# Gathers and scatters of a routed expert layer, issued in smaller pieces between the expert weight tiles

### What does this kernel compute?

```python
def hierarchical_moe(h, w_rg, b_rg, w_re, b_re, w_g, w_u, w_d):
    ...
    out = jnp.zeros_like(t)
    for gi in range(N_EXPERT_GROUPS):
        sl = slice(gi * EXPERTS_PER_GROUP, (gi + 1) * EXPERTS_PER_GROUP)
        act = jax.nn.silu(jnp.einsum("td,edh->teh", t, w_g[sl])) * jnp.einsum("td,edh->teh", t, w_u[sl])
        out = out + jnp.einsum("teh,ehd->td", act * combine[:, sl, None], w_d[sl])
    return out.reshape(b, s, d)
```

### What was edited?

The gather of a turn, two events of eight matmuls with one ScalarE copy of 512 columns each, becomes four events of four matmuls with one copy of 256 columns each; the third copy goes to VectorE and the others stay with ScalarE. The scatter's three parts, issued one behind the other after `V`, are spread over the turn. The order of the weight tiles changes in one place: the first down tile comes ahead of the fifth gate/up tile, and the stream in HBM is laid out in that order too. `V` moves ahead of the fourth gate/up tile. The semaphore counts follow. No matmul is added or removed.

```diff
--- before.py
+++ after.py
@@ -87,7 +87,7 @@
     return out + [("d", n - 1)]
 
 
-GU_D = [("gu", 0), ("gu", 1), ("gu", 2), ("gu", 3), ("gu", 4), ("d", 0), ("d", 1), ("gu", 5), ("gu", 6), ("d", 2),
+GU_D = [("gu", 0), ("gu", 1), ("gu", 2), ("gu", 3), ("d", 0), ("gu", 4), ("d", 1), ("gu", 5), ("gu", 6), ("d", 2),
         ("gu", 7), ("d", 3)]
 
 
@@ -122,30 +122,39 @@
         event("gu", p, 1)
         if d:
             event("T", p - 1, 0)
+        if scatter:
+            event("S", p - 2, 0)
         event("gu", p, 2)
         if p == 0:
             event("rest", 0, 2)
+        event("V", p, 0)
         event("gu", p, 3)
-        event("V", p, 0)
-        if scatter:
-            for j in range(3):
-                event("S", p - 2, j)
-        event("gu", p, 4)
         if d:
             event("d", p - 1, 0)
-            event("d", p - 1, 1)
         if gather:
             event("G", p, 0)
+        event("gu", p, 4)
+        if gather:
+            event("G", p, 1)
+        if d:
+            event("d", p - 1, 1)
         event("gu", p, 5)
+        if scatter:
+            event("S", p - 2, 1)
         event("gu", p, 6)
+        if gather:
+            event("G", p, 2)
+        if scatter:
+            event("S", p - 2, 2)
         if d:
             event("d", p - 1, 2)
-        if gather:
-            event("G", p, 1)
         event("gu", p, 7)
         event("A", p, 0)
         if d:
             event("d", p - 1, 3)
+        if gather:
+            event("G", p, 3)
+        if d:
             event("Y", p - 1, 0)
             event("Y", p - 1, 1)
     for c in range(DC):
@@ -167,8 +176,8 @@
         event("S", PAIRS - 1, j)
 
 
-G_ALL = DC + 2 * (PAIRS - 2)
-G_ACT_ALL, G_DVE_ALL = DC // 2 + 2 * (PAIRS - 2), DC // 2
+G_ACT = {0: 1, 1: 2, 3: 3}
+G_ACT_ALL, G_DVE_ALL = DC // 2 + 3 * (PAIRS - 2), DC // 2 + PAIRS - 2
 S_PART = ((0, 3), (3, 6), (6, 8))
 CHOSEN = (0, 1, 2, 5)
 S_LAST = [(PAIRS - 2, DC // 2 - 1)] + [(PAIRS - 1, m) for m in (1, 3, 5)]
@@ -607,8 +616,8 @@
 
         def gather_read(eng, l, p):
 
-            eng.wait_ge(s("g_high"), G_ACT_ALL * l + DC // 2 + 2 * p)
-            eng.wait_ge(s("g_copy"), G_DVE_ALL * (l + 1))
+            eng.wait_ge(s("g_high"), G_ACT_ALL * l + DC // 2 + 3 * p)
+            eng.wait_ge(s("g_copy"), G_DVE_ALL * l + DC // 2 + p)
 
         def spare_units(eng, unit):
 
@@ -1385,20 +1394,19 @@
                 tok_hi = hhi[:, :, :].rearrange("p c t -> p (c t)")
                 tok_lo = hlo[:, :, :].rearrange("p c t -> p (c t)")
 
-                def gather(bank, c, sel, at=0):
+                def gather(bank, c, sel):
                     for j, tok in enumerate((tok_hi, tok_lo)):
                         for q in range(QT):
-                            mm = pe.matmul(work[bank][:, at:at + T], tok[:, q * D + c * P:q * D + (c + 1) * P],
+                            mm = pe.matmul(work[bank][:, 0:T], tok[:, q * D + c * P:q * D + (c + 1) * P],
                                            sel(q), start=(j + q == 0), stop=(j + q == 2), skip_group_check=True)
-                    return mm
+                    mm.then_inc(s("g_mm"), 1)
 
                 def event(what, p, k):
                     if what == "first":
                         if k >= 4:
                             done = s("g_high") if k % 2 == 0 else s("g_copy")
                             pe.wait_ge(done, (G_ACT_ALL, G_DVE_ALL)[k % 2] * l + (k - 4) // 2 + 1)
-                        gather(k % 4, k, lambda q: select[:, q, 0:2, :].rearrange("p n t -> p (n t)")
-                               ).then_inc(s("g_mm"), 1)
+                        gather(k % 4, k, lambda q: select[:, q, 0:2, :].rearrange("p n t -> p (n t)"))
                     elif what == "V":
                         if p == 0:
                             pe.wait_ge(s("g_copy"), G_DVE_ALL * l + DC // 2)
@@ -1418,13 +1426,12 @@
                         if k == 0:
                             pe.wait_ge(s("selectT_ready"), base + p + 1)
                             pe.wait_ge(s("wslot_read"), 2 * (base + p + 1))
+                        elif k == 3:
+                            pe.wait_ge(s("g_copy"), G_DVE_ALL * l + DC // 2 + p + 1)
                         else:
-                            pe.wait_ge(s("g_high"), G_ACT_ALL * l + DC // 2 + 2 * p + 1)
+                            pe.wait_ge(s("g_high"), G_ACT_ALL * l + DC // 2 + 3 * p + k)
                         n = 2 * (p // 2 + 1)
-                        for j in range(2):
-                            mm = gather(1, 4 * (p % 2) + 2 * k + j,
-                                        lambda q: select[:, q, n:n + 2, :].rearrange("p n t -> p (n t)"), j * T)
-                        mm.then_inc(s("g_mm"), 1)
+                        gather(1, 4 * (p % 2) + k, lambda q: select[:, q, n:n + 2, :].rearrange("p n t -> p (n t)"))
                     elif what == "gu":
                         if k == 0 and p % 2 == 0:
                             gather_read(pe, l, p)
@@ -1442,7 +1449,7 @@
                         pe.wait_ge(s("mprod"), base + p + 1)
                         pe.wait_ge(s("act_turned"), base + p)
                         if p < PAIRS - 2:
-                            pe.wait_ge(s("g_high"), G_ACT_ALL * l + DC // 2 + 2 * (p + 1))
+                            pe.wait_ge(s("g_high"), G_ACT_ALL * l + DC // 2 + 3 * (p + 1))
                         else:
                             pe.wait_ge(s("selectT_ready"), base + p + 1)
                             pe.wait_ge(s("wslot_read"), 2 * (base + p + 1))
@@ -1888,16 +1895,15 @@
 
                 def event(what, p, k):
                     if what == "first" and k % 2 == 0:
-                        act.wait_ge(s("g_mm"), G_ALL * l + k + 1)
+                        act.wait_ge(s("g_mm"), DC * FOURS * l + k + 1)
                         act.activation(xg[:, 0, k, :], work[k % 4][:, 0:T], ACT.Copy).then_inc(s("g_high"), 1)
                     elif what == "V":
                         act.wait_ge(s("selectT_mm"), base + p + 1)
                         act.activation(selectT[:, p, :], work[1][:, 0:T], ACT.Copy).then_inc(s("selectT_ready"), 1)
-                    elif what == "G":
-                        act.wait_ge(s("g_mm"), G_ALL * l + DC + 2 * p + k + 1)
-                        c = 4 * (p % 2) + 2 * k
-                        act.activation(xg[:, (p // 2 + 1) % 2, c:c + 2, :].rearrange("p c t -> p (c t)"), work[1][:, :],
-                                       ACT.Copy).then_inc(s("g_high"), 1)
+                    elif what == "G" and k in G_ACT:
+                        act.wait_ge(s("g_mm"), DC * FOURS * l + DC + 4 * p + k + 1)
+                        act.activation(xg[:, (p // 2 + 1) % 2, 4 * (p % 2) + k, :], work[1][:, 0:T], ACT.Copy
+                                       ).then_inc(s("g_high"), 1)
                     elif what == "A":
                         act.wait_ge(s("pe_tile"), moe_tile(l, "gu", p, 7) + 1)
                         act.activation(pair_a[:, 0, :], work[0][:, 0:T], ACT.Silu).then_inc(s("msilu"), 1)
@@ -2665,7 +2671,7 @@
 
                 def event(what, p, k):
                     if what == "first" and k % 2 == 1:
-                        dve.wait_ge(s("g_mm"), G_ALL * l + k + 1)
+                        dve.wait_ge(s("g_mm"), DC * FOURS * l + k + 1)
                         dve.tensor_copy(xg[:, 0, k, :], work[k % 4][:, 0:T]).then_inc(s("g_copy"), 1)
                     elif what == "rest":
                         for q in range(QT):
@@ -2678,6 +2684,10 @@
                             rows = slice(64 * j, 64 * j + 64)
                             dve.tensor_reduce(rt[rows, 576 + p:577 + p], spread(work[1][rows, T + j:T + j + 1], (2,), (2,)), X_AXIS, ALU.add
                                               ).then_inc(s("wslot_read"), 1)
+                    elif what == "G" and k not in G_ACT:
+                        dve.wait_ge(s("g_mm"), DC * FOURS * l + DC + 4 * p + k + 1)
+                        dve.tensor_copy(xg[:, (p // 2 + 1) % 2, 4 * (p % 2) + k, :], work[1][:, 0:T]
+                                        ).then_inc(s("g_copy"), 1)
                     elif what == "A":
                         dve.wait_ge(s("msilu"), base + p + 1)
                         dve.tensor_tensor(pair_b[:, 0, :], work[0][:, T:2 * T], pair_a[:, 0, :], ALU.mult
```

### What does the profiler show before the change?

The page is one execution under the profiler, slowest core; times in us unless marked ns, Lnnn a source line. Parts: engine busy times, 40 slices in busy tenths (PEclk is TensorE's granted clock), DMA queues, the critical chain, the costliest instruction groups (busy, mean ns, idle before and its releaser), DMA issues.

```text
span 1741.9 us, 29053 instructions
## 1 busy us (share of the span) xinstructions
PE 1664.6 (96%) x11265; PEld 1330.7 (76%) x11275; DVE 940.1 (54%) x1662; ACT 628.3 (36%) x1020; POOL 3.7 (0%) x9
## 2 busy tenths in 40 slices
PE   9999999999989999999998989999999898999998
PEld 8999999899878989999897854444469795444444
DVE  6888868753453768888697531111149764111112
ACT  5543456223355443344514422212242343122122
POOL 0000000000000000000000000000000000000000
PEclk8999999898899999999899999999989999999998
DMA  8998735113333459888244559999934364999993
GB/s 333 364 353 307 270 122 182 61 49 110 127 107 130 160 188 334 309 308 294 74 145 155 220 183 393 377 385 384 380 145 156 109 222 174 375 387 379 384 386 145
DMA packets 115806, 420.95 MB, mean 242 GB/s; under 512 B 12945, under 2 KB 13089, under 8 KB 115569
## 3 DMA queue, kind: packets, MB, share of 16 engines
q1 hardware_dynamic: 114624, 414.19, 65.0%
q0 software_dynamic: 1072, 5.21, 0.9%
HBM read 416.73 MB, written 2.62 MB: 241 GB/s over the span
## 4 chain that ended last, share of the span: by engine, by line
PE 76%; DVE 15%; ACT 5%; issue 3%; DMA 0%; SPq 0%; DVEq 0%; ACTq 0%
PE work L821 19%; PE work L1437 14%; PE acc L821 11%; DVE yconv L2468 6%; PE work L1462 5%; PE work L913 5%; PE work L1391 4%; PE acc L1473 3%; PE work L781 2%; ACT whi L1497 2%; PE work L856 2%; DVE wlo L1940 2%; PE work L898 1%; PE work L791 1%; PE work L764 1%
## 5 line engine op out<-in xcount | busy, mean ns | idle before, releaser
L1940 DVE TENSOR_TENSOR wlo<-raw,whi 128x1024 fp32r<-128x1024 f32 x264 | 321.4, 1223 | 190.5 <-ACT whi L1497 190.2
L1497 ACT ACTIVATE whi<-raw 128x1024 fp32r<-128x1024 f32 x264 | 277.1, 1056 | 283.9 <-PE work L821 188.9
L821 PE MATMUL work<-hhi,whi 128*128 128x256 f32 x1024 | 293.7, 287 | 1.7 <-DVE hlo L1968 0.8
L821 PE MATMUL work<-hlo,whi 128*128 128x256 f32 x1024 | 291.9, 285 | 0.0
L821 PE MATMUL work<-hhi,wlo 128*128 128x256 f32 x1024 | 291.8, 285 | 0.0
L821 PEld LDWEIGHTS work<-hhi,whi 128*128 128x128 f32 x1024 | 198.8, 194 | 3.8 <-DVE wlo L1940 2.5
L821 PEld LDWEIGHTS work<-hlo,whi 128*128 128x128 f32 x1024 | 198.8, 194 | 0.1
L821 PEld LDWEIGHTS work<-hhi,wlo 128*128 128x128 f32 x1024 | 198.6, 194 | 0.0
L2683 DVE TENSOR_TENSOR pair_b<-work,pair_a 128x256 f32<-128x256 f32 x32 | 13.6, 425 | 308.5 <-ACT pair_a L1903 308.5
L1437 PE MATMUL work<-over_splits,xg 128*64 128x512 f32 x480 | 120.8, 607 | 5.9 <-DVE pair_b L2683 5.4
L2046 DVE SCALAR_TENSOR_TENSOR ada_tiles<-ada_tiles,c_act 128x1024 f32<-128x1024 f32 x96 | 116.3, 1219 | 1.5 <-DMA ada_tiles<-ada_d 1.5
(11 more groups left out here) (422 smaller groups left out, 2997.8 us busy)
## 6 DMA issues: line engine op xcount, KB each, us to landing
raw<-wstream_d SPq DMA_DIRECT2D x448, 512.0 KB, 4.7
over_splits<-wstream_d SPq DMA_DIRECT2D x192, 512.0 KB, 6.0
ada_tiles<-ada_d SPq DMA_DIRECT2D x96, 512.0 KB, 5.1
over_pool<-wstream_d SPq DMA_DIRECT2D x48, 512.0 KB, 6.2
bias_rows_d<-rt POOLq DMA_DIRECT2D x1, 1536.0 KB, 11.8
xT<-x_d SPq DMA_DIRECT2D x4, 256.0 KB, 3.8
mem_in<-mem_d POOLq DMA_DIRECT2D x1, 1024.0 KB, 5.4
tb<-bias_rows_d POOLq DMA_DIRECT2D x1, 1024.0 KB, 7.1
```

Of the source, the lines that this page charges most:

```text
L821: mm = pe.matmul(out, a, b, start=(start and k == 0), stop=(stop and k == n - 1), skip_group_check=skip)
L1497: act.activation(whi[n % AHEAD][:], tiles[SLOT[SPLITS[n]]][:], ACT.Copy).then_inc(s("hi_done"), 1)
L1940: dve.tensor_tensor(wlo[n % AHEAD][:], tiles[SLOT[SPLITS[n]]][:], whi[n % AHEAD][:].bitcast(F32), ALU.subtract).then_inc(s("lo_done"), 1)
```

### How long did it take before?

| | before |
|---|---|
| median of 3 executions | 1743.59 us (1740.06 to 1745.48) |
| profiled execution, own time | 1743.59 us |
| span in the profile | 1741.9 us |
| TensorE busy | 1664.6 us (96%) |
| TensorE weight loads busy | 1330.7 us (76%) |
| VectorE busy | 940.1 us (54%) |
| ScalarE busy | 628.3 us (36%) |
| DMA | 420.95 MB, mean 242 GB/s |

### What happened to the run time?

Slower: a run takes 1.6% more time than it did.

| | before | after |
|---|---|---|
| median | 1743.51 us (1740.06 to 1745.48, 4 runs) | 1771.84 us (1769.84 to 1773.09, 4 runs) |
| ratio after to before, 95% interval | | 1.0162 [1.0147, 1.0176] |
| span in the profile | 1741.9 us | 1767.7 us |
| TensorE busy | 1664.6 us | 1691.3 us |
| expert phase of the second layer, second turn to the down tiles behind the last | 240.9 us | 255.7 us |

What follows compares the result with a forecast made beforehand. TensorE's own queue in the expert phases was taken as the bound: 0.8 us in each of 24 full turns (19 us), 2 us in 4 without scatter and 3 us in 4 at the end add 24 us, giving 1767 us, range 1756 to 1777.

Steps and rivals of the forecast that it cites:

- That TensorE's own order is the limit, and not the stream of weights,: Expert phases of both layers: TensorE's order sets the end, busy 89.17 of 90 us, with no wait for a weight transfer.
- The price of a group, 0.35 us,: Expert phases: leaving the expert tiles and coming back costs some 0.35 us; four to seven groups a turn, plus 1.05 us.
- The two tiles of 1.87 us: Two expert tiles take 1.72 us inside a run, but 1.87 where it ends at another kind of matmul, 0.15 more.
- the fixed part of 0.2 to 0.3 us: Gather of 8 at 1.14 us against 16 scatter matmuls at 1.97: about 0.2 to 0.3 of each group is fixed.
- The wait for Silu's product at the end of a turn, filled by the last gather,: Turn's end: the next first tile's wait for Silu and product, about 0.4 us with the drain, is filled: minus 0.4.
- The wait for the last gather's copy: Every second turn: next tile waits for a 0.39 us copy, about 0.35 beyond the fixed cost; plus 0.18 on average.
- That the copies of ScalarE and VectorE lie off the path: Expert phases: the shorter copies of ScalarE and VectorE lie off the path; no time was counted for them.
- The forecast of 0.83 us a turn: Full turns: 1.05 less 0.4 plus 0.18, stated as 0.8 us in each of 24 turns, 19 us.
- The first turn of each layer: The 4 turns without scatter were forecast about 0.45 us longer each, 2 us in all.
- The strongest argument for a faster kernel: Spread pieces switch free; only the filled wait of 0.4 us in 28 turns counts: 1732 us; chance 0.06 faster by over 0.3%.

### Why was the prediction right?

The main cause of the loss is that TensorE changes more often between matmuls with 64 columns of weights (the expert tiles) and matmuls with 128 columns (gathers, scatters, transposes): seven groups of the second kind stand in a full turn in place of four. Each further group costs 0.35 us of fixed time, 0.20 within it and 0.15 in the tiles beside it, on the engine that sets the end. With the gathers of the kernel before merely issued in two pieces of 4 matmuls, which adds 52 such groups and no wait, the expert phases of the two layers (each from its second turn to the down tiles behind its last) grew by 18.4 us and the kernel to 1760.3 us from 1744.6. With plain float32 gathers in that order, weights of 64 columns in place of 128 took 18.1 us off one layer's phase, 0.35 for each group.

- **That TensorE's own order is the limit, and not the stream of weights,** held. It stayed busy (88.06 of 90 us at full clock), no wait of TensorE in the phases is for a transfer, before or after, and the DMA rate fell with it, from 383 to 361 GB/s.
- **The price of a group, 0.35 us,** held: 0.35 in both runs that only cut the gathers, with 52 and with 104 further groups in the phases. Two readings behind it were off without changing the sum. The two tiles of 1.87 us were taken for the end of a run; they stand at its start, right behind a gather, and the pair right ahead of a gather takes 1.72. And the fixed part of 0.2 to 0.3 us came from setting a gather beside the 1.97 us of the scatter, which stands behind another group of the same width; gathers of 8 and of 4 matmuls (1.14 and 0.67 us) give 0.20.
- **The wait for Silu's product at the end of a turn, filled by the last gather,** held. Before, the next turn began 0.50 and 0.30 us, in turn, later than the last two tiles' 1.72 us needed; 0.4 was taken.
- **The wait for the last gather's copy** was foreseen, but taken too small. Where the next turn reads that gather, the time from its first weight load to the next tile is 1541.67 - 1540.45 = 1.22 us, against 1523.59 - 1522.92 = 0.67 in the turn where nothing reads it. That is 0.55 in every second turn, where 0.35 was taken. The timeline of the kernel after, first the turn that waits, then the other:

```profile
1540.45 0.30 PEld L1400 LDWEIGHTS work<-select,hhi 128*128 128x128 f32 x2 [0.81 <-issue]
1541.67 1.94 PE L1444 MATMUL work<-over_splits,xg 128*64 128x512 f32 x8 [0.47 <-ACT xg L1905]
```

```profile
1522.92 0.30 PEld L1400 LDWEIGHTS work<-select,hhi 128*128 128x128 f32 x2 [0.81 <-issue]
1523.59 1.94 PE L1444 MATMUL work<-raw,xg 128*64 128x512 f32 x8
```

- **That the copies of ScalarE and VectorE lie off the path** failed, and with it the scatter was mis-sized. No wait had been counted for its first part, which now follows the transpose of the activation early in the turn. In every second turn it waits for the low part of the down result: ScalarE copies the last gather first (it sat idle for 1.13 us until that gather was done), so VectorE's split ends later. The timeline of the kernel after, the turn with the wait and the one without:

```profile
1525.46 0.44 PE L1457 MATMUL work<-consts,pair_b 128*128 128x128 f32 x2
1526.16 0.39 PE L1480 MATMUL acc<-selectT,yshi 128*128 128x256 f32 x1 [0.26 <-DVE yslo L2701]
```

```profile
1543.54 0.44 PE L1457 MATMUL work<-consts,pair_b 128*128 128x128 f32 x2
1543.73 0.36 PE L1480 MATMUL acc<-selectT,yshi 128*128 128x256 f32 x1
```

  The scatter starts 0.70 us behind the transpose's start in one and 0.19 in the other: 0.51 us. Against that, the scatter no longer stands as a whole behind the group that turns the selection matrix (`V`), where its 16 matmuls had cost 0.11 us more than their pace: with the scatter alone spread, a full turn with one more group grew by 0.24 us and not by 0.35.

For two full turns, one of each kind, the ledger is: four further groups outside the turn's end, 4 x 0.35 = +1.40; the scatter away from `V`, 2 x -0.11 = -0.22; the turns' ends, which took 0.90 + 0.35 us beyond their tiles and gather matmuls in place of 0.50 + 0.30 (the extra time of the tile that begins the run counted in), +0.45; the wait of the first scatter part, +0.51. That is 2.14 us. The starts of the turns give 35.09 us for such two turns after and 32.95 before, 2.14 more. The ledger leaves nothing for the weight tile that changed its place or for `V`, which moved ahead of a tile; neither was run alone. The forecast of 0.83 us a turn (1.05 for three groups, less 0.4, plus 0.18) made 1.66 of it; the missing half microsecond is 0.20 of the copy and 0.29 of the scatter. Over the two layers the phases grew by 29.6 us, and the measured medians lie 28.3 apart, where 24 was forecast.

The first turn of each layer, ahead of these phases, went the other way than forecast: from its first tile to the second turn it took 12.2 us before and 11.3 after in the first layer, 0.9 less, where 0.45 more had been counted. Its wait at the end, for Silu's product, fell from 1.83 to 0.26 us, since before ScalarE copied the second gather ahead of Silu. That this brought the total nearer to the forecast is luck. TensorE's waits for Silu's product in the first layer, 1020 to 1300 us (us in total, times, longest us), before and after:

```profile
PE work L1437 <- DVE pair_b L2683: 3.9, 8, 1.8
```

```profile
PE work L1444 <- DVE pair_b L2693: 0.3, 1, 0.3
```

The share of the waits was tested: with both taken away and every group kept (the fourth gather ahead of the last down tile, the first scatter part behind `V`), the kernel took 1759.9 us, with 18.6 of the 29.6 us still there. With the scatter alone spread, the phases grew by 8.0 us, and its first part didn't wait, which shows that the wait needs the changed gather. The strongest argument for a faster kernel, that the pieces would cost nothing when spread, fails on the runs that only cut the gathers: the phases grew by 0.35 us for each further group. Behind the first turn the smaller copies (256 columns) and the third copy on VectorE had nothing to win: all that TensorE waited for in the second layer's phase before the change, from 1475 to 1720 us, was Silu's product.

```profile
PE work L1437 <- DVE pair_b L2683: 3.8, 8, 1.8
```

### What carries over to other kernels?

Where TensorE is the limit and packs 64-column matmuls side by side, count the borders between them and matmuls of full width, and put the full-width work together; in this kernel each border pair, there and back, costs as much as three gather matmuls of 256 columns (0.35 us against 0.12 each). Read the price from the profile before cutting: compare groups of the same matmuls in two sizes, and a tile inside a run with the one that begins it. Small work put at the end of a turn to fill a wait must be checked for who reads it next, and for what its copy pushes back on ScalarE and VectorE.

### What did the runs show of the hardware?

A change from plain float32 to fp32r at one width shows no such gap: the scatter's first fp32r matmul starts 0.19 us behind the start of two transposes of plain float32 with 128 columns of weights, which take 0.37 where an expert tile follows. A plain float32 pair of 64-column matmuls side by side takes the time of one with 128 columns: 4 such pairs that stream 256 columns need 1.73 us, 4 of full width 1.92 with the 0.20 of the change. A group may be tiny and still pay all of it: with the gathers in pieces of four, two and two matmuls, those of two took 0.43 us, 0.23 of them work.
